# Weight matrices in DRAM as blocks of 128 rows by 1024 columns instead of 128 rows by 4096

### What is the reference?

```python
h = rms_norm(x, norm_g)                                   # x: 4096 x 1024 per core
u_lru, q, k, v, g_lr, q_xa, gate = split(h @ w_in)        # w_in: 1024 x 4624
y_lru = rg_lru(causal_depthwise_conv(u_lru, conv_w, conv_b), ...)
y_gla = gla(q, k, v, g_lr, ...)                           # chunks of 64
y_xa  = memory_cross_attention(q_xa, rms_norm(mem, mem_norm_g), w_mem_kv)   # 256 memory tokens
y = concatenate([y_lru, y_gla, y_xa]) * silu(gate)
out = rms_norm(x + y @ w_out, final_norm_g)               # w_out: 2048 x 1024
```

### What was edited?

The host lays each weight transfer's 128 rows of 4096 float32 out as four blocks of 128 rows by 1024, and the transfers name them as such. A row of one block is contiguous in DRAM (4 KB), and the next 4 KB of the same partition now lie 512 KB further on. What arrives in SBUF, the number of transfers, their order and their waits are unchanged. WGL, WAI and the constants are as before.

```diff
-    w1_d = dram("w1", [9, 128, 8 * 512])
+    w1_d = dram("w1", [9, 4, 128, 1024])
     wgl_d = dram("wgl", [128, 8 * 32])
-    wkv_d = dram("wkv", [2, 128, 8 * 512])
-    w2_d = dram("w2", [4, 128, 4 * D])
+    wkv_d = dram("wkv", [2, 4, 128, 1024])
+    w2_d = dram("w2", [4, 4, 128, D])
...
             def w1l(p):
-                e.dma_start(out=W1[:, p, :, :].rearrange("p c n -> p (c n)"), in_=w1_d[p]).then_inc(ld_w1[p], 16)
+                e.dma_start(out=W1[:, p, :, :].rearrange("p (c i) n -> p c (i n)", i=2), in_=w1_d[p].rearrange("c p n -> p c n")).then_inc(ld_w1[p], 16)
 
             def wkvl(i):
-                e.dma_start(out=WKV[:, i, :, :].rearrange("p c n -> p (c n)"), in_=wkv_d[i]).then_inc(ld_wkv[i], 16)
+                e.dma_start(out=WKV[:, i, :, :].rearrange("p (c i) n -> p c (i n)", i=2), in_=wkv_d[i].rearrange("c p n -> p c n")).then_inc(ld_wkv[i], 16)
...
-                e.dma_start(out=W2[:, 4 * r:4 * r + 4, :].rearrange("p c n -> p (c n)"), in_=w2_d[r]).then_inc(ld_w2[min(r, 2)], 16)
+                e.dma_start(out=W2[:, 4 * r:4 * r + 4, :], in_=w2_d[r].rearrange("c p n -> p c n")).then_inc(ld_w2[min(r, 2)], 16)
...
-                e.dma_start(out=W2G[:, :, :].rearrange("p c n -> p (c n)"), in_=w2_d[2][:, i * 2048:(i + 1) * 2048]).then_inc(ld_w2g, 16)
+                e.dma_start(out=W2G[:, :, :], in_=w2_d[2][2 * i:2 * i + 2].rearrange("c p n -> p c n")).then_inc(ld_w2g, 16)
...
-    w1 = np.stack([win[:, :, o:o + n].transpose(1, 0, 2).reshape(128, -1) for o, n in cols])
+    w1 = np.stack([win[:, :, o:o + n].reshape(4, 2, 128, 512).transpose(0, 2, 1, 3).reshape(4, 128, 1024) for o, n in cols])
...
-    w2 = f(inp["w_out"][0]).reshape(4, 4, 128, D).transpose(0, 2, 1, 3).reshape(4, 128, -1)
+    w2 = f(inp["w_out"][0]).reshape(4, 4, 128, D)
```

More of the change, by code:

```diff
@@ L2102, in host_layout @@
     cols = [(O_LRU, 512), (O_LRU + 512, 512)] + [(O_GATE + 512 * i, 512) for i in range(4)] + [(O_V, 512), (O_Q, 512), (O_XQ, 512)]
-    w1 = np.stack([win[:, :, o:o + n].transpose(1, 0, 2).reshape(128, -1) for o, n in cols])
+    w1 = np.stack([win[:, :, o:o + n].reshape(4, 2, 128, 512).transpose(0, 2, 1, 3).reshape(4, 128, 1024) for o, n in cols])
     wgl = np.tile(win[:, :, O_GLR:O_GLR + 16].transpose(1, 0, 2), (1, 1, 2))
-    wkv = f(inp["w_mem_kv"][0]).reshape(8, 128, 2, 512).transpose(2, 1, 0, 3).reshape(2, 128, -1)
-    w2 = f(inp["w_out"][0]).reshape(4, 4, 128, D).transpose(0, 2, 1, 3).reshape(4, 128, -1)
+    wkv = f(inp["w_mem_kv"][0]).reshape(4, 2, 128, 2, 512).transpose(3, 0, 2, 1, 4).reshape(2, 4, 128, 1024)
+    w2 = f(inp["w_out"][0]).reshape(4, 4, 128, D)
     wai = np.stack([f(inp["lru_w_a"][0]), f(inp["lru_w_i"][0])]).transpose(2, 0, 1, 3).reshape(128, -1)
```

### What does the profiler show before the change?

How to read it: one execution, slowest core, us unless ns; L and a number is a source line. 1 busy time by engine, 2 the same in 40 slices (tenths; PEclk the granted TensorE clock), 3 DMA queues, 4 the chain that set the end, 5 groups by cost and what they waited for, 6 DMA issues and landing times.

```text
span 959.9 us, 26704 instructions; the slowest of 8 cores (954.7 to 959.9 us)
## 1 busy us (share of the span) xinstructions
PE 875.7 (91%) x7050; PEld 623.8 (65%) x7116; DVE 737.6 (77%) x1396; ACT 791.1 (82%) x1562; POOL 436.3 (45%) x833
## 2 busy tenths in 40 slices
PE   5567869999999999999999999999999999999996
PEld 2354746758676776768676776768676776767662
DVE  3465647878888788888888888888878888886874
ACT  2357559898888889898888989898888989889992
POOL 2231334525555453535554453534544452642662
PEclk9989979999999999999999999999999999999998
DMA  8899984160423315151522315141322416032213
GB/s 164 177 158 192 187 127 84 34 144 18 120 64 95 84 39 139 35 132 30 116 68 75 99 36 147 34 131 31 116 69 64 109 35 150 13 94 68 62 34 122
DMA packets 89632, 88.75 MB, mean 92 GB/s; under 512 B 74129, under 2 KB 74641, under 8 KB 87441
## 3 DMA queue, kind: packets, MB, share of 16 engines
q1 hardware_dynamic: 86896, 71.52, 28.6%
q0 software_dynamic: 2448, 15.47, 10.6%
q10 hardware_dynamic: 146, 0.05, 0.0%
HBM read 67.88 MB, written 16.78 MB: 88 GB/s over the span
## 4 chain that ended last, share of the span: by engine, by line
PE 63%; issue 10%; ACT 7%; DVE 7%; DMA 6%; POOL 6%; DVEq 1%; POOLq 1%; ACTq 0%; SPq 0%
PE pb L262 23%; PE pb L403 11%; PE pb L391 10%; PE pb L247 8%; DMA KTM<-KD 2%; ACT P L849 2%; POOL UB L1697 2%; DMA PT<-P 2%; DVE P L1350 2%; PE pb L380 1%; PE pb L369 1%; PE pb L442 1%; POOL sbf L1729 1%; POOL LM L1704 1%; PE pb L278 1%
## 5 line engine op out<-in xcount | busy, mean ns | idle before, releaser
L262 PE MATMUL pb<-ht,W 128*128 128x256 bf16 x3072 | 366.6, 275 | 7.1 <-ACT sgl L783 3.2
L262 PEld LDWEIGHTS pb<-ht,W 128*128 128x128 bf16 x3072 | 296.5, 98 | 53.9 <-issue 18.0
L1219 DVE SCALAR_TENSOR_TENSOR LU<-pb,PV,LU 128x256 f32<-128x256 f32 x384 | 169.1, 477 | 35.3 <-ACT LU L741 21.5
L1697 POOL CAST UB<-LU 128x256 bf16<-128x256 f32 x128 | 64.8, 507 | 248.5 <-DVE LU L1219 247.6
L247 PE MATMUL pb<-ht,W 128*128 128x259 bf16 x1024 | 138.8, 281 | 1.7 <-DVE ht L1156 0.9
L1704 POOL TENSOR_TENSOR LM<-LM,IU 128x256 f32<-128x256 f32 x128 | 88.0, 693 | 95.2 <-ACT LM L775 95.1
L1241 DVE TENSOR_TENSOR_SCAN LM<-LA,HST,LM 128x256 f32<-128x256 f32 x128 | 111.9, 883 | 23.9 <-POOL LM L1704 23.9
L391 PE MATMUL pb<-W,sgl 128*128 128x512 bf16 x482 | 116.4, 379 | 9.1 <-DVE IU L1233 6.0
L403 PE MATMUL pb<-W,sgx 128*128 128x512 bf16 x497 | 119.5, 379 | 0.7
L247 PEld LDWEIGHTS pb<-ht,W 128*128 128x128 bf16 x1024 | 99.6, 100 | 28.6 <-issue 4.4
L741 ACT ACTIVATE LU<-pb,PV 128x256 f32<-128x256 f32 x128 | 71.4, 558 | 28.1 <-PE pb L247 26.2
(11 more groups left out here) (136 smaller groups left out, 1553.3 us busy)
## 6 DMA issues: line engine op xcount, KB each, us to landing
xl<-x SPq DMA_DIRECT2D x64, 512.0 KB, 6.1
out<-xl SPq DMA_DIRECT2D x31, 512.0 KB, 2.7
W<-w POOLq DMA_DIRECT2D x12, 1024.0 KB, 15.1
WKV<-wkv POOLq DMA_DIRECT2D x2, 1024.0 KB, 16.1
W2G<-w SPq DMA_DIRECT2D x2, 1024.0 KB, 18.0
MX<-mem SPq DMA_DIRECT2D x2, 512.0 KB, 13.7
WAI<-wai POOLq DMA_DIRECT2D x1, 512.0 KB, 14.8
PT<-P SPq DMA_TRANSPOSE x32, 3.1
```

The source lines that it names most:

```text
L262: m = e.matmul(out=PB[b][:, off + i * T:off + (i + 1) * T], lhsT=W1[:, piece, dc, (c0 + i) * 128:(c0 + i + 1) * 128], rhs=HT[t % 2][:, dc, ...
L1219: m = e.scalar_tensor_tensor(out=LU[:, n % 4, :], in0=PB[b][:, kk:kk + T], scalar=pv(PV_CONVW + 4 * c + kk), in1=LU[:, n % 4, :], op0=ALU. ...
L1697: e.tensor_copy(out=UB[:, n % 4, :], in_=LU[:, n % 4, :]).then_inc(p_ub, 1)
```

### How fast was the old version?

| | |
|---|---|
| time, median of 3 (lowest to highest) | 962.25 us (962.25 to 965.99) |
| profiled execution | span 959.9 us on the slowest core, 954.7 us on the fastest |
| busy share of the span | TensorE 91%, ScalarE 82%, VectorE 77%, GpSimd 45% |
| GpSimd's queue (casting loads) | 2448 packets, 15.47 MB as written, 10.6% of 16 engines' span |
| SyncE's queue | 86896 packets, 71.52 MB, 28.6% |
| weight loads, median issue to landing | W 15.1 us, WKV 16.1 us, W2G 18.0 us |
| transpose PT<-P, median issue to landing | 3.1 us |

### What happened to the run time?

Run time stayed within half a per cent, up by 0.31%.

The changed kernel takes 966.61 us, the kernel before 962.93 us in the same comparison (20 runs each): ratio 1.0031, 95% interval 1.0018 to 1.0044. The ratio is taken over the runs in which no half of the chip ran at a lower clock, and is not exactly that of the medians. The changed kernel is 0.3% slower, where 955 us had been forecast. The profiled execution's span is 963.5 us against 959.9.

A forecast was written before the change was run, and what follows sets the result against it. TensorE bounds the kernel behind about 145 us; before that the 16 DMA engines are nearly full. Gains 1.0 + 6.9 + up to 3, about 10 us, less 3 given back, leave 7 us: 955 us, 8 in 10 between 945 and 966.

The forecast's parts named there:

- DMA engines alternate between queues descriptor by descriptor: First 145 us: quarter-size weight descriptors give SyncE's transposes and x loads turns four times as often; 6 to 8 us each.
- the transpose of P would therefore fall from 17.6 to 6 to 8 us: SyncE's queue, first 145 us: this transpose, 17.55 us beside 16 KB weight descriptors, was estimated at 6 to 8 us.
- TensorE's 6.9 us of waiting and up to 3 us of clock would come back: TensorE's 6.9 us wait for ScalarE's P goes; with the idle gap gone, up to 3 of 15.64 busy us return.
- The 1.0 us at the transpose of KD: TensorE's wait for the transpose of KD, early in the kernel, counted as 1.0 us of gain.
- GpSimd's stand at the last load would shorten only a little: GpSimd's 18.0 us wait for W2G's cast shortens only as far as that load does; 3 us taken off the gain.
- The strongest way to the other side: WKV and first blocks some 4 us late each, TensorE waits, GpSimd writes four times the descriptors: 968 us.

### Why was the prediction wrong?

**The main cause.** The kernel became 0.3% slower because a gap in GpSimd's weight queue closed. In the kernel before, the last weight load was issued at 123.2 us, when the load ahead of it was about to land (125.2 us), and the first transpose of P, on SyncE's queue, finished while the weight queue was empty. In the changed kernel the second half of W2G landed sooner, the last load that waits for it went out at 119.0 us, and the queue stayed full: the transpose took 23.9 us instead of 17.6, ScalarE waited 16.8 us for it instead of 10.1, TensorE 13.6 instead of 6.9. With the last load held back until that transpose had landed, and nothing else altered, the changed kernel took 961.85 us (ratio 0.9975 instead of 1.0031); the same edit on the kernel before, which had kept the gap in its trace, gave 962.16 us (0.9985, its interval reaching 1.0004).

**That DMA engines alternate between queues descriptor by descriptor, so that quarter-size descriptors speed up SyncE's transfers: right in kind, too large in size.** While the transpose of KD ran, 274 of its pieces passed beside 274 weight descriptors in 12 us of the kernel before, and 325 beside 323 in 4 us of the changed one: 3.6 times as fast. Yet that transpose fell only from 23.6 to 13.0 us (I had 6 to 8), since its first piece moved over 4 us after its issue in both kernels, which the estimate left out. The second half of W2G fell from 15.1 to 12.7 us. The Trainium skill, page "DMA: Bandwidth & Descriptors", section on queues, rings and completion order, says that each DMA engine goes round its queues packet by packet. The trace agrees, with one descriptor as the turn; the page's typical packet of 9 to 17 descriptors is not what these counts show.

**That the transpose of P would therefore fall from 17.6 to 6 to 8 us: the step that failed.** I read its 17.55 us as turns against 16 KB descriptors, like those of the KD transpose. For the most part they were not. A transpose of twice the size of KD's, 23.6 us against the same descriptors, would have needed far more than 17.6; that was to be read beforehand. It had been waiting for some 10 us behind 1 MB of W2G in its own queue (issued at 105.9, landed at 121.0 us). From 119 to 123 us only 77 of its 1024 pieces had taken turns with 82 descriptors of 16 KB, and from 124 to 126 us, with the weight queue empty, 1383 pieces of this and the next transpose passed. Shorter turns could save little of that. With the last load held back in the changed kernel, where the turns are shorter and the gap is kept, the transpose still took 18.0 us on the slowest core. With W2G put behind it as well it took 15.3 us, with 64 turns for each engine; 6 to 8 us was not to be had beside a full weight queue.

**That TensorE's 6.9 us of waiting and up to 3 us of clock would come back: wrong with it.** The wait doubled, and the granted clock of 120 to 144 us went from 0.79 to 0.64. The 1.0 us at the transpose of KD did come back, and with what followed TensorE was 1.9 us ahead at 113 us. That is all that the change gained.

**That GpSimd's stand at the last load would shorten only a little: right in size (18.0 to 16.1 us), wrong in sign.** I took it as a gain given back in part. The earlier release was the damage.

**The strongest way to the other side: right that it could end slower (968 us, measured 966.61), for another reason.** The fear was that the weights would land late and TensorE wait for them. WKV did take longer to land, a median of 20.2 us instead of 16.1, and each load held GpSimd 0.2 us longer. Neither reached TensorE: none of its early waits in the changed kernel ends with a weight load. The Trainium skill, page "DMA: Bandwidth & Descriptors", section on the anatomy of a DMA on the GpSimd path, calls descriptor generation small, so that many can be emitted before the cost shows. The trace agrees: 0.61 us for a load of W1 in 128 descriptors, 0.81 us in 512.

**What stays open.** Why a transpose issued beside a full weight queue moves its first piece only 4 us later is not known, nor why the DMA engines moved so little just after the start of the last load in 16 KB descriptors. Where that slow stretch caught the transpose of P, on two cores of a kernel with only W1 and WKV in blocks, it took 31.2 and 32.5 us and that kernel took 974.61 us. With the gap kept in both, the two layouts differ by 0.3 us (961.85 and 962.16), less than these runs resolve.

### What carries over to other kernels?

When a short transfer on the critical path shares the DMA engines with bulk loads, read from the queue's packet counts whether it waits for turns, for its own queue, or runs in a gap of the other queue; only the first gets shorter with smaller descriptors. A change that lets a bulk load be issued earlier can close such a gap: order the load explicitly behind the transfer that matters (here worth about 0.5%) and don't leave it to timing. Where the time is that of the slowest core, it is enough that one of the eight loses such a race.

### What was new about the hardware?

- Casting loads in descriptors that read 4 KB took the engines a little longer than in descriptors that read 16 KB: for the same 15.47 MB in 180 us, 56.0 to 57.7% of 16 engines against 51.5 to 54.3% on cores 1 to 7. On core 0 the two looked equal (56.3% against 56.7%) only because 16 of the large ones were in work for 7 us each.
- 256-byte pieces of a transpose pass beside a full weight queue at one piece for each weight descriptor, with both sizes: 23 pieces in a microsecond beside 16 KB descriptors, 81 beside 4 KB ones. A 1024-piece transpose that takes 3.1 us in the median took 18.9 to 23.9 us in the changed kernel.
- A load issued up to about 3 us before the one ahead of it landed did not disturb the transpose (overlap up to 3.1 us: 16.9 to 18.0 us); its first packet moved 2.2 to 3.2 us after its issue in the kernel before.
- When the last load in 16 KB descriptors started beside transposes, the DMA engines could fall to a fifth of their rate for up to 14 us (198 to 41 GB/s on one core) although packets were in work. The cause is not shown.
